# A hybrid decoder layer: group norm by wide products, fewer small turns, and the attention branch by seven block products

### What is the reference?

```python
# ssd_branch, end (per group of 256 channels)
yg = y.reshape(b, t, SSM_GROUPS, D_INNER // SSM_GROUPS)
yg = yg * lax.rsqrt(jnp.mean(yg * yg, axis=-1, keepdims=True) + EPS)
...
conv_prompt = xbc[:, -(CONV_W - 1):]            # the last rows before the convolution are outputs too
...
mix = sigmoid(ga) * (attn_o @ w_attn_br) + sigmoid(gm) * (ssm_o @ w_ssm_br)
x = x + mix @ w_out
h = rmsnorm(x, norm2_w)
return x + (silu(h @ w_ffn_gate) * (h @ w_ffn_up)) @ w_ffn_down
```

### Which lines change?

Three things at once. (1) The group norm: two 260-column products with a matrix of ones put the sum of squares on all partitions; ScalarE takes the root of 128x520, VectorE the reciprocal in two halves, between chunks; the spreading products and the copy go, and the multiplication by the norm moves from before the turns to after the third chunk. (2) Turns: GpSimd gathers the 11 tail columns of four tiles in one tile of 44 (`tails`), which one product turns; the four turns of 24 state rows become one of 96. (3) Three of the four gate pairs and all four attention pairs are made by seven block products, all gates before the attention projections; the gate of the first pair stays plain, and the sigmoid's half is folded into the mixing.

```diff
             def step_aux(g, prev):
-                pe.wait_ge(S("scl_in"), 48 * g + 48)
+                pe.wait_ge(S("scl_in"), 64 * g + 64)
                 pe.wait_ge(S("dense_read"), 6 * g + N_SSM + 4)
                 if prev:
                     pe.wait_ge(S("h_done"), 4 * g)
-                for i in range(4):
-                    mm = pe.transpose(ps[0:11, 5, i * P:(i + 1) * P], raw[:, i, SEQ:SEQ + 11], ident)
-                mm.then_inc(S("ctok_done"), 1)
-                for i in range(4):
-                    mm = pe.transpose(ps[:, 4, i * 24:(i + 1) * 24], scl[:, i * P:(i + 1) * P], ident[0:24, 0:24])
+                pe.wait_ge(S("dconv_steps"), 8 * g + 1)
+                pe.matmul(ps[0:44, 5, 0:P], tails[:], ident, start=True, stop=True).then_inc(S("ctok_done"), 1)
+                mm = pe.transpose(ps[:, 4, 0:96], scl, ident[0:96, 0:96])
 ...
             def step_norm(g):
                 pe.wait_ge(S("sqg_added"), g + 1)
-                sum_squares(pe, g + 1, sqg[:, 0, :])
+                for h in range(2):
+                    mm = pe.matmul(ps[:, 6 + h, 0:TH], ones, sqg[:, 0, h * TH:(h + 1) * TH], start=True, stop=True)
+                mm.then_inc(S("norm_summed"), 1)
 ...
                 if prev:
-                    pe.wait_ge(S("norm_copied"), 2 * g + 2)
+                    pe.wait_ge(S("norm_root"), 2 * g + 2)
 ...
                 D(1)
-                if prev:
-                    spread_norm(pe, g)
                 step_turn(g, prev)
 ...
+            def root_group(g):                     # ScalarE
+                act.wait_ge(S("norm_summed"), g + 1)
+                if not isinstance(g, int) or g > 1:
+                    act.wait_ge(S("ssm_ready"), 2 * g - 2)
+                act.activation(two(rbg), tile_out(3), ACT.Sqrt, scale=1.0 / 256,
+                               bias=eps[:, 0:1]).then_inc(S("norm_root"), 2)
 ...
                 if prev:                           # VectorE, group
-                    norm(g - 1)
 ...
                     if c < 2:
                         masked(g, c + 2)
+                        if prev:
+                            recip_half(g, c)
                     if c == 0 and not more:
                         rank_keys()
+                    if prev and c == 2:
+                        norm(g - 1)
 ...
                 if prev:                           # GpSimd, group
                     add_squares(i - 1)
+                g.wait_ge(S("dense_read"), 6 * i + N_SSM + 4)
+                if prev:
+                    g.wait_ge(S("ctok_done"), i)
+                ends = raw[:, :, SEQ:SEQ + 11]
+                g.tensor_tensor(tails[:].rearrange("p (i t) -> p i t", t=11), ends,
+                                ones[:, 0:44].rearrange("p (i t) -> p i t", t=11), ALU.mult).then_inc(S("dconv_steps"), 1)
 ...
+            pe.wait_ge(S("vector_mark"), DO_READY)
+            product_1(0)
+            for q in range(0, Q_OUT):              # 3 gate pairs, 4 attention pairs
+                first = SUMS_GA if q == 0 else SUMS_ATT if q == Q_ATT else None
+                product_6(q, sums=first)
+                if q == 0:
+                    pe.wait_ge(S("dense_read"), N_OUT)
+                head(q, sums=first)
+                if q + 1 < Q_OUT:
+                    product_1(q + 1)
+                else:
+                    product_1(q + 1, m1=3, ready=("mixed", 8))
+                tail(q, sums=first)
             for q in range(Q_OUT, Q_FFN):
                 first = SUMS_MIX if q == Q_OUT else None
-                product_6(q, sums=first)
+                if first is not None:
+                    product_6(q, m1=3, sums=first)
+                    product_1(q, m0=3, ready=("mixed", 8))
+                    product_6(q, m0=3, sums=first)
+                else:
+                    product_6(q)
 ...
+            def mixed(q):                          # VectorE
+                it, out = q - Q_ATT, stages_att[(q - Q_ATT) % 2]
+                v.wait_ge(S("c11_out"), q + 1)
+                v.wait_ge(S("gate_read"), 2 * min(it, Q_ATT))
+                v.wait_ge(S("dense_read"), N_OUT)
+                for j in range(2):
+                    v.wait_ge(S("combined"), 5 * q + MADE_C12 + j)
+                    v.scalar_tensor_tensor(out[j], gates_att[2 * it + j], 1.0, out[j], ALU.add, ALU.mult).then_inc(S("att_gated"), 1)
+                for j in range(2):
+                    v.wait_ge(S("att_gated"), 2 * it + j + 1)
+                    m = mix[:, 2 * it + j, :]
+                    v.scalar_tensor_tensor(m, out[j], 0.5, m, ALU.mult, ALU.add).then_inc(S("mixed"), 1)
+                v.wait_ge(S("mixed"), 8 + 2 * it + 2)
+                sums(MIX_B, MIX_T, it, SUMS_MIX)
+            for q in range(Q_OUT):
+                out = gates_att[2 * q + 2:2 * q + 4] if q < Q_ATT else stages_att[(q - Q_ATT) % 2]
+                add_u2(q, out)
+                if q > Q_ATT:
+                    mixed(q - 1)
+                weight_sums(q + 1)
+                add_others(q, out)
+                if q < 2:
+                    sums(ATT_B, ATT_T, 2 * q, SUMS_ATT)
+                    sums(ATT_B, ATT_T, 2 * q + 1, SUMS_ATT)
+            mixed(Q_OUT - 1)
```

More of the change, by code:

```diff
@@ L111, in build @@
         eps = sb("eps", [P, 1])
+        tails = sb("tails", [P, 44])
         ps = ctx.enter_context(nc.psum_tensor("ps", [P, 8, 512], F32))
@@ L263, in build @@
         scl, ra = R(ra, 512)
-        scl = scl[0:24, :]
+        scl = scl[0:96, 0:P]
         smallg, sa = W(sa, 512)
         ctok, sa = W(sa, 512)
+        ctok = ctok[0:44, 0:P]
         assert sa <= keep and ra <= 3 * SLOT, (sa, ra)
@@ L330, in build @@
         MIX_B, XN_B, HID_B = halves(mix, 4), halves(xn[:], 4), halves(hid, 11)
-        MIX_T = [sums_at(ssm_flat, i * 4 * TH, 4) for i in range(4)]
+        ATT_B = halves(uT[:], 4)
+        GA_T = MIX_T = [sums_at(ssm_flat, i * 4 * TH, 4) for i in range(4)]
+        ATT_T = [sums_at(ssm_flat, 4 * T * 2 + i * 4 * TH, 4) for i in range(4)]
+        gates_att = [gate[:, 0, :], gate[:, 1, :]] + [work[:, 7232 + i * T:7232 + (i + 1) * T] for i in range(6)]
+        stages_att = [[stage[:, 0, :], stage[:, 1, :]], [work[:, 10352 + i * T:10352 + (i + 1) * T] for i in range(2)]]
         XN_T = [sums_at(uT_flat, i * 4 * TH, 4) for i in range(4)]
@@ L374, in build @@
         N_IQ, N_QKV, N_SSM, N_SBR = 2, 10, 22, 70
-        N_ATT, N_OUT, N_FFN, N_DOWN, N_END = 86, 102, 110, 154, 162
+        N_ATT, N_OUT = 86, 88
         SBR_TILES = [N_SBR + 6, N_SBR + 8, N_SBR + 10, N_SBR + 14]
@@ L383, in build @@
         F_DOWN = [21, 12, 16, 6, 6, 11, 0, 0, 0]
-        Q_OUT, Q_FFN, Q_DOWN, Q_END = 0, 4, 26, 30
-        SUMS_MIX, SUMS_XN, SUMS_HID = 0, 16, 32
+        Q_ATT, Q_OUT, Q_FFN, Q_DOWN, Q_END = 3, 7, 11, 33, 37
+        SUMS_GA, SUMS_ATT, SUMS_MIX, SUMS_XN, SUMS_HID = 0, 16, 32, 48, 64
         DONE_6, DONE_7, DONE_2, DONE_5, DONE_3, DONE_4 = 1, 2, 3, 4, 5, 6
@@ L404, in units @@
         def units(q):
+            if q < Q_OUT:
+                it, kind = (q + 1, 0) if q < Q_ATT else (q - Q_ATT, 1)
+                s = ATT_SLOTS[it][kind]
+                return [(s, 4, 16 * (F_ATT[s] + it // 3 + 1))]
             if q < Q_FFN:
-                s = OUT_SLOTS[q]
+                s = OUT_SLOTS[q - Q_OUT]
                 return [(s, 4, 16 * (F_OUT[s] + 1))]
@@ L420, in pair_sums @@
         def pair_sums(q):
-            if q < Q_DOWN:
-                spaces = [SUM_B if q % 2 else SUM_A]
-            elif q % 2 == 0:
+            if q < Q_OUT:
+                spaces = [[work[:, 4160 + 1536 * (q % 2) + 512 * i:4160 + 1536 * (q % 2) + 512 * (i + 1)] for i in range(3)]]
+            elif q < Q_DOWN:
+                spaces = [SUM_B if (q - Q_OUT) % 2 else SUM_A]
+            elif (q - Q_DOWN) % 2 == 0:
                 spaces = [[ring[:, s].rearrange("p k c -> p (k c)")[:, i * 512:(i + 1) * 512] for i in range(3)] for s in (2, 5)]
@@ L445, in operands @@
                     of += [part[:, k, :] for k in range(n)]
-            b, t = (MIX_B, MIX_T) if q < Q_FFN else (XN_B, XN_T) if q < Q_DOWN else (HID_B, HID_T)
+            b, t = (XN_B, GA_T) if q < Q_ATT else (ATT_B, ATT_T) if q < Q_OUT else (MIX_B, MIX_T) if q < Q_FFN else (XN_B, XN_T) if q < Q_DOWN else (HID_B, HID_T)
             return a, [b[0][0], b[1][0], b[1][1], t[3], t[0], t[1], t[2]]
         def banks(q):
-            return [3 * (q % 2) + i for i in range(3)]
+            return [4, 5, 3] if q == 0 else [3 * ((q - Q_OUT) % 2) + i for i in range(3)]
         def w_block(w, c0, n=2 * P, k0=0, kt=KT):
@@ L523, in root_norm, with spread_no @@
                                bias=eps[0:rows, 0:1]).then_inc(S("norm_root"), 1)
+        def spread_no(e):
+            return e - NG if e else 0
         def recip_norm(v, e):
@@ L530, in copy_norm @@
         def copy_norm(act, e, out):
-            act.wait_ge(S("norm_spread"), e + 1)
+            act.wait_ge(S("norm_spread"), spread_no(e) + 1)
```

(149 more changed lines are left out.)

2 lines of the change are left out of this document (removed).

### What does the profiler show before the change?

The page is one execution under the profiler, slowest core; times in us unless marked ns, Lnnn a source line. Parts: engine busy times, 40 slices in busy tenths (PEclk is TensorE's granted clock), DMA queues, the critical chain, the costliest instruction groups (busy, mean ns, idle before and its releaser), DMA issues.

```text
span 1546.3 us, 20898 instructions
## 1 busy us (share of the span) xinstructions
PE 1497.3 (97%) x7581; PEld 1274.2 (82%) x7581; DVE 815.9 (53%) x1703; ACT 440.3 (28%) x979; POOL 122.4 (8%) x160
## 2 busy tenths in 40 slices
PE   6999898899999999999999999999999999999998
PEld 5787587788888888888888888888788888888887
DVE  3410887624777777778775100122766666664232
ACT  3121412624455555546634110000121011010001
POOL 1000111101001101101100610000000000010000
PEclk7999898999999999999999999999999999999999
DMA  7112012213553553462437423221222223302221
GB/s 226 38 31 83 14 50 79 89 57 93 158 151 101 141 163 97 141 175 74 139 118 249 138 89 101 82 78 59 82 82 82 82 82 93 98 21 76 75 75 56
DMA packets 159842, 151.43 MB, mean 98 GB/s; under 512 B 12138, under 2 KB 150922, under 8 KB 158234
## 3 DMA queue, kind: packets, MB, share of 16 engines
q1 hardware_dynamic: 152642, 134.28, 28.2%
q0 software_dynamic: 2816, 8.39, 1.9%
q10 hardware_dynamic: 4320, 7.87, 1.8%
HBM read 137.38 MB, written 13.37 MB: 97 GB/s over the span
## 4 chain that ended last, share of the span: by engine, by line
PE 90%; DVE 4%; DMA 2%; ACT 2%; issue 2%; DVEq 0%; SPq 0%; ACTq 0%; POOLq 0%; POOL 0%
PE ps L478 49%; PE ps L1207 24%; PE ps L1223 4%; PE ps L945 1%; PE ps L1056 1%; PE ps L1050 1%; DVE ssm_o L1837 1%; PE ps L828 1%; PE ps L795 1%; PE ps L506 1%; PE ps L1053 1%; PE ps L514 1%; PE ps L1299 1%; PE ps L956 1%; DMA ring<-in_w_ssm_br 1%
## 5 line engine op out<-in xcount | busy, mean ns | idle before, releaser
L478 PE MATMUL ps<-xn,ring 128*128 128x260 f32 (+1 forms) x2752 | 628.7, 386 | 5.8 <-ACT work L1364 1.9
L478 PEld LDWEIGHTS ps<-xn,ring 128*128 128x128 f32 (+1 forms) x2752 | 518.9, 191 | 88.7 <-issue 3.8
L478 PE MATMUL ps<-ssm_o,ring 128*128 128x260 f32 x512 | 114.6, 383 | 1.7 <-DMA ring<-in_w_ssm_br 1.7
L478 PEld LDWEIGHTS ps<-ssm_o,ring 128*128 128x128 f32 x512 | 96.4, 190 | 16.4 <-issue 2.1
L1207 PE MATMUL ps<-uT,ring 128*128 128x260 f32 x352 | 84.3, 382 | 0.0
L1984 DVE SCALAR_TENSOR_TENSOR work<-work 128x512 f32<-128x512 f32 x96 | 67.6, 768 | 25.3 <-ACT work L1492 25.3
L1207 PEld LDWEIGHTS ps<-uT,ring 128*128 128x128 f32 x352 | 66.9, 190 | 10.3
L1633 ACT ACTIVATE work<-ps 128x260 f32<-128x260 f32 x30 | 11.6, 388 | 175.9 <-PE ps L1207 175.9
L1628 ACT ACTIVATE work<-ps 128x260 f32<-128x260 f32 x30 | 11.6, 388 | 170.7 <-DVE xT L2231 87.8
L2208 DVE TENSOR_TENSOR work<-ps,work 128x260 f32<-128x260 f32 x30 | 12.9, 429 | 89.0 <-PE ps L1207 89.0
L478 PE MATMUL ps<-uT,ring 128*128 128x260 f32 x256 | 56.9, 383 | 0.4 <-DVE uT L2145 0.4
(11 more groups left out here) (436 smaller groups left out, 2286.0 us busy)
## 6 DMA issues: line engine op xcount, KB each, us to landing
ring<-in_w_in SPq DMA_DIRECT2D x34, 1024.0 KB, 5.3
ring<-in_w_ffn_gate SPq DMA_DIRECT2D x11, 1024.0 KB, 5.3
ring<-in_w_ffn_up SPq DMA_DIRECT2D x11, 1024.0 KB, 5.3
ring<-in_w_in SPq DMA_DIRECT2D x16, 512.0 KB, 8.3
work<-in_state_ssm SPq DMA_DIRECT2D x16, 512.0 KB, 8.2
work<-sample_rows SPq DMA_DIRECT2D x8, 1024.0 KB, 4.7
out<-work SPq DMA_DIRECT2D x16, 512.0 KB, 4.3
ring<-in_w_ssm_br SPq DMA_DIRECT2D x8, 1024.0 KB, 9.9
```

The source lines that it names most:

```text
L478: mm = pe.matmul(ps[0:m, 2 * pair + h, 0:TH], lhs[k], rhs[k][:, h * TH:(h + 1) * TH], start=(k == 0), stop=(k == len(lhs) - 1))
```

### How fast was the old version?

| | |
|---|---|
| median of 3 runs | 1549.6 us |
| profiled execution | 1548.24 us, span 1546.3 us |
| TensorE products busy | 1497.3 us (97%), 7581 instructions |
| VectorE busy | 815.9 us (53%) |
| ScalarE busy | 440.3 us (28%) |
| GpSimd busy | 122.4 us (8%) |
| chain that ended last | PE 90%, DVE 4%, DMA 2%, ACT 2%, issue 2% |
| granted TensorE clock, mean | 0.986 |

### Did it help?

The kernel now needs 0.94% more time.

The changed kernel takes 1564.4 us (median of four, 1560.3 to 1565.5) against 1549.5 us (also a median of four): the ratio is 1.0094, with a 95% interval of 1.0073 to 1.0116. It is slower by some 15 us; 2 were forecast.

A forecast was written before the change was run, and what follows sets the result against it. TensorE was taken to bound the kernel in the scan loop's passes and the attention branch. Attention -5, seven passes +9 and the scan's end -2 summed to +2 us, near 1552 us, range 1538 to 1562.

The forecast's parts named there:

- The wait for the tails: Scan loop, convolution-tail turn: TensorE stands still 3.3 us or more for a GpSimd product behind the addition of squares.
- products and turns saved: Scan loop: spreading products, most small turns and a 0.4 us copy wait leave TensorE's path, near -2.8 us a pass.
- the fourth chunk: Scan loop: reciprocals between the state updates that products wait for cost 0.4 us a pass here.
- the wait's price: Scan loop: TensorE's standstill entered the sum as 3.3 us or more a pass, with no term for the clock.
- the loop and its end: Scan loop: net about +1.3 us a pass, +9 us in seven passes; the end of the scan saves 2 us.
- Attention branch: Output tile pairs by seven block products: seven pairs give back 12.3 us, late VectorE work leaves about -5 us.
- late sums: Last three attention pairs: VectorE's fourth sum comes 1.7 us late in each; the last mixing ends some 2.5 us late.
- Reciprocals: Scan loop, VectorE: they grow to two halves of 1.7 us between state updates that the products wait for.
- The way to the other side: Scan loop: squares added before TensorE reaches the turn, loop gains 2.5 us a pass, time 1530 us; faster 0.38.

### Why was the prediction wrong: a standstill was priced by its own length?

Forecast were 1552 us and 1538 to 1562 us; measured were 1564.4 us. The main cause of the slower time is a new wait in the scan loop with a half clock behind it: TensorE waits 3.1 us in each of seven passes for a GpSimd product that stands behind GpSimd's addition of squares, and in six of the seven the granted clock then falls to 0.50, so that 3.67 us of products take 4.5 to 6.1 us. With the wait filled by products of no use the kernel took 1550.1 us where the kernel before took 1547.05; with the two GpSimd blocks exchanged it took 1538.0 us.

- **The wait for the tails: right in place and size.** The forecast read from the profile before that TensorE would come to the turn at 641.29 us and GpSimd's addition would end at 643.84, and said 3.3 us or more, net +1.3 us a pass. The wait was 3.13 us, and the one pass in which the clock held was 56.89 us against 55.50, +1.4 us. That the net came out so well is partly luck. The terms as written (-2.8 us of products and turns saved, 3.3 us of wait, 0.4 us at the fourth chunk) add up to +0.9 and not to +1.3; and what was saved was about 2.2 us (16.26 against 14.09 us from the turn to the dense tile behind the second group of turns). One row was misread: the 0.60 us are the turns of the tails, not of the state rows, and one turn of 0.42 us took their place.
- **The step that failed: the wait's price.** The sum counted a standstill as its own length and took everything behind it at the old speed. The five passes after the first with this wait took 58.68 us in the mean, 1.8 us more than the first, in which the clock held. The seventh shows it too (16 instructions in 4.75 us instead of 3.67). Six such passes cost about 10.6 us (9.0 between the turns, 1.6 behind the seventh). The forecast for the loop and its end was +9 - 2 = +7 us; measured were +19.6, of which 9.0 are left without the half clock. The Trainium skill, page "TensorE: Matmul & The Clock Gate", Part 1 (The HAM clock gate), says that the clock gate follows how busy TensorE has been and that it knows two levels, 1.2 and 2.4 GHz. The rows agree: granted clock 0.50, then 1.00, nothing lasting in between.
- **The same price elsewhere.** After a wait of 2.02 us for weights, after the two waits at the join of the attention branch with the output projection, and after a wait of 2.51 us in the output pairs, the changed kernel ran at half clock for a while, 1.5 to 1.7 us each. The last of these waits stands unchanged in the kernel before, 2.51 us long, and there the clock held. Together with the loop that is about 15.5 us, the whole of the difference between the spans. Without it the stretches add up to about 0 where +2 was forecast: the loop and its end 9.0 against 7, the attention branch -7.8 against -5, and the start 1.7 us earlier, which was not forecast. That these offset each other is chance.
- **Attention branch: right in kind, close in size by two errors.** Forecast was -12.3 us for the products and some 7 us given back to late sums, -5. VectorE was late by 0.71, 0.71 and 1.15 us where 1.7 us had been estimated for each, and by 2.2 us at the join where 2.5 had been, 4.8 us in all; the half clock behind the join, not forecast, took 1.7 us of the difference away again, and the trace shows -6.1 us. This part alone made the kernel before 7.2 us faster.
- **Reciprocals: right in size, mostly hidden.** Two of 1.77 us a pass were forecast as 1.7. The fourth chunk's products came 0.2 us later than before (2.04 against 1.84 us behind the start of the dense tile ahead of them), where 0.4 had been estimated. In the last pass the reciprocals also push back VectorE's ranking, and TensorE waits 1.02 us for the state update there.
- **The way to the other side was half right.** Were the addition of squares out of the way, the forecast said, the loop would gain 2.5 us a pass and the time would be 1530 us. (Its own terms, -5 for attention, seven times -2.5, and -2, give 1525; 1530 leaves the attention branch out.) With the two GpSimd blocks exchanged the loop gained 0.85 us a pass (54.65 us) and the kernel took 1538.0 us, 9 us less than the kernel before. TensorE then comes to the next turn earlier than the activation does, and waits 1.06 us there; and the clock fell behind shorter waits in the last pass and at the join. With the attention part alone the kernel took 1539.9 us, so the norm and the turns together brought some 2 us beyond it.

What stays open is when a standstill brings the clock down. It held in the first pass after a wait of 3.03 us, in the kernel before after one of 2.51 us, behind the join's waits of 1.03 and 1.17 us with the attention part alone, and behind the seven waits of some 1.1 us for the activation with the GpSimd blocks exchanged. It fell after waits of 2.02, 2.51 and 3.13 us in the changed kernel, and in the last pass after one of 1.02 us with the wait for the tails filled or taken away. The runs show that the fall follows a standstill, not which ones.

### What carries over to other kernels?

When a change puts a wait into an engine whose clock follows its load, price it at the wait plus the products behind it at half clock: here 3.1 us of waiting cost a further 1.8 us in most passes. A wait need not bring the clock down each time, so give the price a range. Before moving work to an engine with time to spare, look at what stands ahead of it in that engine's order when the result is wanted; exchanging two blocks on GpSimd, 8% busy, was worth 1.6% of the time by the ratios to the kernel before (1.0094 and 0.9931, each to its own runs of that kernel, so a little uncertain). And where less busy time comes with a longer span, look for waits and read the granted clock too: a product at half clock counts as busy for longer, so the busy time shows only part of the work that went. Here the time without a product grew by 27 us, the products got about 15.5 us longer by the clock, and yet the busy time fell by 11 us.

### What did the runs show of the hardware that was not expected?

- Products of no use, 2.8 us a pass in a wait of 3.1 us, brought the kernel from 1.0094 to 1.0012 of the time before: the clock held behind all seven waits.
- The same 2.51 us wait in the same code was followed by full clock in the kernel before (a block product in 1.99 us) and by half clock in the changed kernel (3.51 us) and in the three other kernels profiled (3.06 to 3.51 us).
- A wait of 1.02 us, in the last pass of the loop and close behind one of 0.4 to 0.5 us, was followed by half clock with the two GpSimd blocks exchanged (eight matrix instructions in 3.31 us) and by full clock in the changed kernel (1.92 us).
- A float32 reciprocal on VectorE took 1.77 us for 128x260, against 0.43 us for an addition or subtraction of two tiles of the same shape.
